# Weight sums formed by adding DMAs in DRAM, a new order at the layer's end, and channel sums on halves and quarters of the array

### Which function is being tuned?

```python
for l in range(DEPTH_2):
    h = rms_norm(x, pre_norm_g[l])
    proj = h @ w_in[l]
    (a_val, a_glu, a_gate, b_q, b_f, b_i, b_gate,
     c_xbc, c_dt, c_z, d_cq, d_ckv, d_kr, d_gate) = jnp.split(proj, split_at, axis=-1)
    y_a = conformer_conv_branch(...)   # conv, layer_norm, silu, product, gate
    y_b = hgrn2_branch(...)            # gated recurrence, rms_norm per head of 64, gate
    y_c = ssd_branch(...)              # state space, rms_norm per group of 128, gate
    y_d = mla_branch(...)              # rms_norm of cq (256) and ckv (128), attention, gate
    y = jnp.concatenate([y_a, y_b, y_c, y_d], axis=-1) @ w_out[l]
    x = x + rms_norm(y, post_norm_g[l])
```

### Which lines change?

GpSimd issues 84 DMAs that write the weight sums to a tensor in DRAM, by copies and by transfers that add, from the first feed-forward gate on; the ring then loads the sums as blocks of their own, and VectorE no longer forms them. The signs of some sums are turned for that. The four `side_sum` go to the start of the layer. The order of the first output pair's products and of the last gate, which is now done in two halves of the positions, is changed. `d_sums` and `c_sums` use 64 columns of ones, and `b_diag` and `b_sums` quarters of 64 x 64, so that results for different channels stand in different halves of a bank; they are read by two instructions where one read them before.

```diff
+PRODUCTS = (0, 1, 2, 3, 5, 4, 6)
+USE = {j: PRODUCTS for j in PAIRS}
+USE[NPROJ] = (0, 3, 4, 5, 2, 1, 6)
+OUT_ORDER = [(g, x) for g in range(2) for x in USE[NPROJ + 2 * g]]
...
+                for k, (j, y) in enumerate(LOADS):
+                    if l == 0 and (j, y) == (PAIRS[0], 1):
+                        sp.wait_ge(SEMS["w_sums"], 16 * NSUMS)
+                    load(LAYER0 + NLOADS * l + k, load_source(l, j, y))
...
                 def late(j, *products):
-                        if x == 2:
-                            slot(r1)
-                            pe.wait_ge(*n("sa_ready", 2 if j == 22 else 1))
-                        if x == 5:
+                        y, z = place_of(j, x)
+                        if z == 0:
+                            slot(ring_at(l, j, y))
+                        if (j, x) == (PAIRS[0], 2):
                             pe.wait_ge(*n("sa_ready"))
...
                 def d_sums():
-                    for b in range(2):
-                        ins = mm(bank(2), c("ones"), SQD[:, b, :], start=(b == 0), stop=(b == 1))
-                    ins.then_inc(SEMS["ba2"], 1)
-                    take(3)
-                    mm(bank(3), c("ones"), SQD[:, 2, :], start=True, stop=True).then_inc(SEMS["ba3"], 1)
+                    half_ones = c("ones", 0, 64)
+                    mm(bank(2)[0:64], half_ones, SQD[:, 0, :], start=True, stop=False)
+                    mm(bank(2)[64:128], half_ones, SQD[:, 2, :], start=True, stop=True)
+                    mm(bank(2)[0:64], half_ones, SQD[:, 1, :], start=False, stop=True).then_inc(SEMS["ba2"], 1)
...
+                def head_sums(src, b0, who):
+                    low, high = slice(0, 64), slice(64, 128)
+                    take(b0)
+                    take(b0 + 1)
+                    for rows, cc, b, o in ((low, 0, b0, low), (high, 0, b0 + 1, high), (low, 1, b0, high), (high, 1, b0 + 1, low)):
+                        ins = mm(bank(b)[o], c("ones")[rows, 0:64], src[rows, cc, :], start=True, stop=True)
+                        if cc:
+                            ins.then_inc(SEMS[f"{who}{b}"], 1)
...
                 def b_diag():
                     pe.wait_ge(*n("b_mul"))
-                    for cc in range(2):
-                        take(6 + cc)
-                        mm(bank(6 + cc), c("pair64"), MB[:, cc, :], start=True, stop=True).then_inc(SEMS[f"bd{6 + cc}"], 1)
+                    head_sums(MB, 6, "bd")
...
                 def b_sums():
                     pe.wait_ge(*n("b_tok"))
+                    head_sums(SQB, 4, "ba")
...
                 def c_sums():
                     pe.wait_ge(*n("c_tok"))
+                    take(4)
                     for g in range(2):
+                        ins = mm(bank(4)[64 * g:64 * g + 64], c("ones", 0, 64), SQC[:, g, :], start=True, stop=True)
+                    ins.then_inc(SEMS["ba4"], 1)
...
-                late(26, 2, 3, 5, 4)
+                late(26, 2, 3)
                 c_sums()
-                late(26, 6)
+                late(26, 5, 4, 6)
...
# ScalarE
-                late(26, 3, 5, 4)
+                late(26, 3)
                 log_exp()
+                late(26, 5)
+                full(4)
                 for g in range(2):
-                    full(4 + g)
-                    released(af(RC[:, g, :], bank(4 + g), ACT.Ln, bias=epsc[:, 0:1], scale=1.0 / P), 4 + g)
+                    for rows in (slice(0, 64), slice(64, 128)):
+                        ins = af(RC[rows, g, :], bank(4)[64 * g:64 * g + 64], ACT.Ln, bias=epsc[rows, 0:1], scale=1.0 / P)
+                released(ins, 4)
+                late(26, 4)
                 step(act.drain())
                 af(RC[:, :, :], RC[:, :, :], ACT.Exp, scale=-0.5).then_inc(SEMS["c_act"], 1)
                 nc.scalar.preload_act_table_set("exp_and_others")
+                late_gate(26, HF[1])
                 late(26, 6)
-                late_gate(26)
-                log_exp()
...
                 for g, x in OUT_ORDER:
                     out_copied(g, x)
+                    if (g, x) == (0, 0):
+                        late_gate(26, HF[0])
+                    if (g, x) == (0, 3):
+                        log_exp()
...
# GpSimd
+            pool.wait_ge(SEMS["ffg"], 1)
...
+            for l, j in pairs:
+                a11, a12, a21, a22 = weight_blocks(l, j)
+                for x, src in ((3, a21), (2, a11), (5, a21), (4, a12)):
+                    sum_step(l, j, x, src)
...
+            pool.wait_ge(SEMS["w_sums"], 16 * sums[0])
+            for l, j in pairs:
+                a11, a12, a21, a22 = weight_blocks(l, j)
+                sum_step(l, j, 3, a22, accum_op=ALU.add)
+                sum_step(l, j, 5, a11, accum_op=ALU.add)
+            pool.wait_ge(SEMS["w_sums"], 16 * sums[0])
+            for l, j in pairs:
+                sum_step(l, j, 2, sum_block(l, j, 3), accum_op=ALU.add)
+            pool.wait_ge(SEMS["w_sums"], 16 * sums[0])
+            for l, j in pairs:
+                sum_step(l, j, 4, sum_block(l, j, 2), accum_op=ALU.add)
...
# VectorE
+                for x in range(4):
+                    side_sum(x)
                 gated(0)
...
-                weight_sum(22, 0)
                 xs(3)
-                weight_sum(22, 1)
...
                 join()
                 out_side(0)
-                out_weight(0, 0)
                 late_add(26, 0)
-                out_weight(0, 1)
                 c_end()
+                a_end(HF[1])
                 late_add(26, 1)
-                a_end()
                 join()
+                out_side(2)
                 out_side(1)
-                out_side(2)
+                a_end(HF[0])
+                join()
                 out_side(3)
-                out_weight(1, 0)
-                out_weight(1, 1)
                 out_add(0, 0)
```

More of the change, by code:

```diff
@@ L119, with place_of, layer_loads @@
 LATE_DST = {22: 26, 24: 24, 26: 22}
-LATE_ORDER = (0, 1, 2, 3, 5, 4, 6)
-OUT_ORDER = [(0, 0), (0, 3), (1, 0), (0, 1), (0, 2), (0, 4), (0, 5), (0, 6), (1, 3), (1, 1), (1, 2), (1, 4), (1, 5), (1, 6)]
+PAIRS = LATE + (NPROJ, NPROJ + 2)
+PRODUCTS = (0, 1, 2, 3, 5, 4, 6)
+USE = {j: PRODUCTS for j in PAIRS}
+USE[NPROJ] = (0, 3, 4, 5, 2, 1, 6)
+OUT_ORDER = [(g, x) for g in range(2) for x in USE[NPROJ + 2 * g]]
+def place_of(j, x):
+    return divmod(USE[j].index(x), 2)
+def layer_loads():
+    loads = []
+    for j in range(NPROJ + KD):
+        if j in PAIRS:
+            loads += [(j, y) for y in range(4)]
+        elif j - 1 not in PAIRS:
+            loads.append((j, 0))
+    return loads
+LOADS = layer_loads()
+NLOADS = len(LOADS)
+LOAD_AT = {key: k for k, key in enumerate(LOADS)}
+NSUMS = LAYERS * (8 * len(PAIRS) + 2)
 def in_bank(l, j):
@@ L387, in build, with ring_at, weight_blocks, sum_block @@
         SIDE = X[:].rearrange("p a b -> p (a b)")[:, 0:4096].rearrange("p (x a b) -> p x a b", x=4, a=4)
-        LATE_W = {22: (PJ2[:, 22, :], PJ2[:, 23, :], PJ2[:, 19, :]), 24: (CA[:, 0, :], CA[:, 1, :], PJ2[:, 16, :]),
-                  26: (PJ2[:, 19, :], R[:, 0:SEQ], POSF[:, :])}
         LATE_GT = {j: GT[0 if j == 24 else 1] for j in LATE}
+        GATE_GT = {22: GT[1], 24: GT[0], 26: GT[0]}
         OSIDE = SC[:, 0:4096].rearrange("p (x a b) -> p x a b", x=4, a=4)
         YLO, YHI = PJ2[:, 24:28, :], PJ2[:, 20:24, :]
-        OUT_W = [(PJ2[:, 12, :], PJ2[:, 13, :], PJ2[:, 16, :]), (PJ2[:, 14, :], PJ2[:, 15, :], PJ2[:, 17, :])]
         OUT_Z = [PJ2[:, 8:10, :], PJ2[:, 10:12, :]]
         LAYER0 = a["wst"].shape[0] - LAYERS * (NPROJ + KD)
+        def ring_at(l, j, y=0):
+            return (LAYER0 + NLOADS * l + LOAD_AT[j, y]) % WSLOTS
+        def weight_blocks(l, j):
+            w0, w1 = (a["wst"][LAYER0 + (NPROJ + KD) * l + j + x] for x in range(2))
+            return w0[:, 0:512], w0[:, 512:1024], w1[:, 0:512], w1[:, 512:1024]
+        def sum_block(l, j, x):
+            y, z = place_of(j, x)
+            return a["wsum"][l, PAIRS.index(j), y, :, 512 * z:512 * z + 512]
+        def load_source(l, j, y):
+            slot_ = a["wst"][LAYER0 + (NPROJ + KD) * l + j]
+            if j not in PAIRS or USE[j][2 * y:2 * y + 2] == (0, 1):
+                return slot_
+            if y == 3:
+                return weight_blocks(l, j)[3]
+            return a["wsum"][l, PAIRS.index(j), y]
+        def pair_block(l, j, x):
+            y, z = place_of(j, x)
+            return ring[:, ring_at(l, j, y), 512 * z:512 * z + 512]
         def bank(b):
@@ L424, in _, with load @@
             w = a["wst"]
-            def load(k):
+            def load(k, src=None):
                 if k >= WSLOTS:
                     sp.wait_ge(*n(f"w_free{k % WSLOTS}"))
-                sp.dma_start(ring[:, k % WSLOTS, :], w[k]).then_inc(SEMS[f"w_ready{k % WSLOTS}"], 16)
+                src = w[k] if src is None else src
+                sp.dma_start(ring[:, k % WSLOTS, 0:src.shape[1]], src).then_inc(SEMS[f"w_ready{k % WSLOTS}"], 16)
             n.base["w_free3"] = 1
@@ L451, in _ @@
```

(151 more changed lines are left out.)

65 lines of the change are left out of this document (21 added, 44 removed).

### Where does the old version spend its time?

The page is one execution under the profiler, slowest core; times in us unless marked ns, Lnnn a source line. Parts: engine busy times, 40 slices in busy tenths (PEclk is TensorE's granted clock), DMA queues, the critical chain, the costliest instruction groups (busy, mean ns, idle before and its releaser), DMA issues.

```text
span 1481.8 us, 19050 instructions
## 1 busy us (share of the span) xinstructions
PE 1459.8 (99%) x7324; PEld 1106.2 (75%) x7324; DVE 963.4 (65%) x1709; ACT 456.2 (31%) x950; POOL 43.6 (3%) x40
## 2 busy tenths in 40 slices
PE   9999999999999999999999999999999999999997
PEld 6886777888888888888888854555878845556875
DVE  6849477623778666777634257778784476877864
ACT  3674544430121111111100142233543342243442
POOL 0252000000000000000000000000000000000000
PEclk9999999999999999999999999999999999999999
DMA  5211111142113222222222232112132312111132
GB/s 218 86 43 58 57 58 58 58 162 86 71 58 115 85 86 86 85 86 86 85 86 95 73 118 71 43 58 72 44 127 87 115 57 71 43 58 43 58 123 77
DMA packets 38297, 120.10 MB, mean 81 GB/s; under 512 B 4000, under 2 KB 8352, under 8 KB 37696
## 3 DMA queue, kind: packets, MB, share of 16 engines
q1 hardware_dynamic: 37872, 116.66, 22.5%
q0 software_dynamic: 336, 2.23, 0.4%
HBM read 112.58 MB, written 6.29 MB: 80 GB/s over the span
## 4 chain that ended last, share of the span: by engine, by line
PE 91%; DVE 6%; DVEq 1%; issue 1%; ACT 1%; DMA 0%; SPq 0%; ACTq 0%
PE PS L865 21%; PE PS L962 16%; PE PS L932 9%; PE PS L685 5%; PE PS L536 5%; PE PS L1234 4%; PE PS L809 4%; PE PS L1411 3%; PE PS L990 3%; PE PS L1387 3%; PE PS L525 2%; PE PS L641 2%; PE PS L1033 1%; PE PS L1081 1%; PE PS L1049 1%; PE PS L779 1%
## 5 line engine op out<-in xcount | busy, mean ns | idle before, releaser
L962 PE MATMUL PS<-HN,ring 128*128 128x512 f32 x576 | 258.0, 595 | 0.0
L962 PEld LDWEIGHTS PS<-HN,ring 128*128 128x128 f32 x576 | 107.1, 190 | 120.9 <-issue 118.6
L865 PE MATMUL PS<-SC 128*128 128x257 f32 x624 | 144.0, 380 | 1.7 <-DVEq L2221 1.6
L1746 ACT ACTIVATE SC<-PS 128x257 f32<-128x257 f32 x60 | 23.1, 384 | 371.4 <-PE PS L865 292.3
L865 PEld LDWEIGHTS PS<-SC 128*128 128x128 f32 x624 | 118.2, 190 | 19.5 <-DVEq L2221 2.5
L2857 DVE SCALAR_TENSOR_TENSOR SC<-SC 128x512 f32<-128x512 f32 x120 | 90.1, 751 | 6.0 <-DVE SC L2840 1.0
L865 PE MATMUL PS<-HN,ring 128*128 128x257 f32 x352 | 79.8, 380 | 0.0
L865 PEld LDWEIGHTS PS<-HN,ring 128*128 128x128 f32 x352 | 66.8, 190 | 9.5
L536 PE MATMUL PS<-HN,ring 128*128 128x257 f32 (+1 forms) x320 | 71.6, 383 | 0.0
L536 PEld LDWEIGHTS PS<-HN,ring 128*128 128x128 f32 x320 | 60.4, 190 | 10.1 <-issue 1.0
L1234 PE MATMUL PS<-HN,ring 128*128 128x256 f32 x256 | 56.4, 380 | 0.0
(11 more groups left out here) (582 smaller groups left out, 2657.0 us busy)
## 6 DMA issues: line engine op xcount, KB each, us to landing
ring<-wst SPq DMA_DIRECT2D x188, 512.0 KB, 3.3
outT<-X SPq DMA_DIRECT2D x18, 256.0 KB, 4.4
X<-xT SPq DMA_DIRECT2D x16, 264.0 KB, 5.7
X<-outT SPq DMA_DIRECT2D x16, 256.0 KB, 5.0
V<-small POOLq DMA_DIRECT2D x2, 1024.0 KB, 7.1
outT<-X SPq DMA_DIRECT2D x4, 384.0 KB, 2.6
V<-s5w SPq DMA_DIRECT2D x1, 1280.0 KB, 10.5
consts<-cst SPq DMA_DIRECT2D x1, 1236.0 KB, 13.1
```

Source lines behind the costliest of these rows:

```text
L865: ins = mm(PS[at % 8 // 2][:, at % 2, 0:257], left[:, b * P:b * P + P], right[:, b, :], start=(b == 0), stop=(b == 3))
L962: ins = mm(bank(b), ring[:, r, i * P:i * P + P], HN[:, i, 0:SEQ], start=(i == 0), stop=(i == KD - 1))
```

### What were the times without the change?

| what | value |
|---|---|
| median of three runs | 1483.83 us (1483.76 to 1484.14) |
| the profiled execution's own time | 1483.91 us |
| span of its trace | 1481.8 us |
| PE busy | 1459.8 us (99%) |
| DVE busy | 963.4 us (65%) |
| ACT busy | 456.2 us (31%) |
| POOL busy | 43.6 us (3%) |
| DMA traffic | 120.10 MB, mean 81 GB/s |
| chain that ended last | PE 91%, DVE 6% |

### What was predicted before the run?

TensorE was taken to bound the kernel in the two layers. From 1483.8 us, 7.4 us of channel sums came off and 1.9 us lost at the layer's end went back on: 1478.3 us, between 1473 and 1483.5 us.

### Faster or slower?

The kernel needs nearly the same time, 0.14% more.

The changed kernel takes 1486.47 us (median of 20 runs, 1485.25 to 1488.8) where the kernel before takes 1484.51 us in the same series (1483.72 to 1485.58): a ratio of 1.0014, 95% interval 1.0008 to 1.002. It is slower by about 2 us, and its runs spread over 3.6 us where those of before spread over 1.9 us. The profiled execution took 1485.49 us, the second fastest of the 20; its span is 1483.7 us.

A forecast was written before the change was run, and what follows sets the result against it.

The forecast's parts named there:

- the 1505 us: Strongest way to end slower: adding DMAs run one after another, past the first late products, with adds slower than plain loads.
- the longer list of loads: Loads of the ring, with the weight sums as added blocks: should be hidden by the ring, no cost given.
- The sums on parts of the array: TensorE's channel sums in the two layers: 3.7 us less a layer, 7.4 us in two.
- The query and key sums: Channel sums in each layer: their third product, 0.86 us, hides beside the others.
- The sums over heads for the second norm, The diagonal sums over heads: One of three pairs of whole sums in each layer: should fall from 1.90 to about 0.95 us.
- The sums at the layer's end: Last channel sum, feeding the root and gate: its gain of 0.95 us a layer is eaten, 1.9 us in two.
- the two extra logarithms: ScalarE's added reads of the halves at the layer's end: two such instructions take 1.26 us now, so ScalarE gains that much.
- the weight sums' leaving VectorE: Weight sums taken off VectorE: gives little by itself, as no wait of TensorE is put down to them.
- The waits on ScalarE's bank copies: TensorE's waits in the out products for accumulator banks ScalarE has not yet copied: 4.9 us, expected to stay.
- The four side sums: Moved to the layer's start, where VectorE should be idle; no cost given.
- The adds: Among 84 sum DMAs from 447 us on; one after another at 7.1 us they would take 596 us, to 1043 us.

### Why was the prediction wrong?

Forecast were 1478.3 us, between 1473 and 1483.5 us and 5.5 us faster than before; measured are 1486.47 us, 2 us slower.

**The main cause is the burst of DRAM copies in the feed-forward stage.** GpSimd issues 44 copies of 256 KB within 23 us from 447 us on. They share the DMA engines with the ring's weight loads, whose median landing time goes from 3.7 to 9.9 us. The loads are issued about 11 us before they are read, and in three pairs the later one takes 12.1 to 12.9 us. Three times TensorE has to wait for a block, 3.8 us in all. After the longest of these waits, 2.16 us, its granted clock falls to 0.50, so that the next group of 16 products takes 5.39 instead of 3.63 us. By the timelines 6.2 us are lost between 440 and 506 us: 3.8 in the waits, 1.8 in the slow group and the rest in the distances between the starts of the groups beside them. With the same transfers issued two at a time and nothing else changed (the paced kernel) it took 1480.04 us, and without any of the transfers 1479.8 us: the loss is gone.

The Trainium skill says on its page "DMA: Bandwidth & Descriptors", section "Issuing engines are not separate DMA queues", that transfers started by the scalar, sync or gpsimd engine run on the same 16 DMA engines and interleave. The trace agrees: beside GpSimd's copies SP's loads take 2.7 times as long (9.9 against 3.7 us).

**The step that failed.** The prediction priced the sum DMAs only by their end: if they ran one after another they might finish after the first layer needs them. They did not; the last group of them was issued at 570 us, and the first load of a sum is issued at 1020 us (no row gives the 1505 us that it named for the case that they did). What was left out is their cost while they run. The prediction said that the ring would hide the longer list of loads, and never asked what else would be in the DMA queues between 447 and 570 us. The average DMA share of that stage, 0.24 before, looked like ample room; the burst of 11.5 MB (44 x 256 KB) keeps the engines near full until about 490 us and makes a load take longer than the 11 us that the ring gives it.

**The sums on parts of the array were mis-sized.** Predicted was that sums on halves and quarters of the array take 0.86 + 3 x 0.95 = 3.7 us a layer off TensorE, of which 0.95 us would be lost again at the layer's end. That is 2.8 us a layer net; measured are 2.0 us, and that holds gains of other parts of the change.

- The query and key sums (`d_sums`): 0.71 us a layer (2.58 to 1.87 us) for 0.86 predicted. Right in kind.
- The sums over heads for the second norm (`b_sums`): 0.69 us for 0.95. The products themselves went from 1.90 to 1.02 us, so concurrent quarters do work. On its page "TensorEngine Tiling (Array Packing)", section "Key Properties", the Trainium skill says that tiles work independently of each other; the 1.02 us agrees.
- The diagonal sums over heads (`b_diag`): 0.03 us in the first layer and 0.36 us in the second for 0.95, by a run of the paced kernel with these sums on the whole array again. TensorE went from 1.88 to 1.09 us there and then waited for VectorE, whose chain (a score, three taps, the weighing that frees a bank) runs beside it and was not shortened: in the first layer the product behind came 0.10 us sooner. Before, the trace showed hardly a wait there, because the product filled the time: no wait is not the same as being on the path.
- The sums at the layer's end (`c_sums`): the prediction expected the two extra logarithms to eat the gain. They cost more than it. With whole sums and two logarithms (1.27 us for 2.77) in the paced kernel the layer's end was 1.10 us shorter, 49.89 instead of 50.99 us, and the kernel 2.15 us faster, at 1477.89 us.

**What was underrated on the other side.** The prediction gave no gain to the weight sums' leaving VectorE and to the new order at the layer's end. With the whole sums there, the stage from the state products to the last four output blocks takes 49.89 us where before it took 51.72: 1.8 us a layer from the rest of the change in that stage, since the sums are then as before. TensorE's waits for bank copies fall by 1.55 us a layer in that kernel (4.9 to 1.8 us in two). Whether the order, the gate in two halves or VectorE's lighter load brings it was not tried apart.

**Luck.** With the copies paced, the kernel comes within 2 us of the forecast of 1478.3 us, and 4.8 of the 5.5 us are there (1484.85 us before in that series). That does not bear the sum out. The four sums on parts of the array together brought 0.3 us in the first layer and 0.7 us in the second, where 2.8 us were forecast, and most of the rest came from what the forecast put at nothing.

**What held.** The waits on ScalarE's bank copies stay, 4.9 us before and 4.5 us after, but only because the four half logarithms take back what the rest of the change had won. The four side sums at the layer's start cost next to nothing: in both layers they fill a time in which VectorE had stood idle (8.11 us before, 1.32 us after), and VectorE's next work begins 14.7 instead of 14.6 us after the stage's start. The adds finished in time.

### What carries over to other kernels?

Work put on the DMA queues "for free" in a stage where they stand idle on average still has to be paced. Compare how long a prefetch takes to land beside the burst with how early it is issued, here 12 to 13 us against 11 us; a second burst that filled the engines as much but left the loads at 10.5 us cost TensorE nothing. A wait after every two transfers turned a loss of 2 us here into a gain of nearly 5 us. Before counting a shortened product as gained, look for the chain that runs beside it: where the next product waits for another engine that the shortening does not reach, the gain turns into a wait. Splitting a result over halves of the partitions took nearly half of TensorE's time off a sum here (1.88 to 1.08 us) but doubled the instructions that read it (1.27 to 2.77 us), and where the reader was the engine that set the end, the kernel lost.

### What did the runs show of the hardware?

A logarithm over 64 partitions and 512 columns takes as long as one over 128: four halves took 2.77 us (0.69 us each), two whole ones 1.27 us (0.63 us each). A single wait of 2.16 us was followed by a fall of the granted clock to 0.50 that cost another 1.8 us (5.39 against 3.63 us for one group); the wait of 1.31 us 15 us earlier was followed by a group of 3.71 us. Copies of 256 KB within DRAM land in 3.6 us (median) when two are in flight beside the ring, and in 14.6 us in the burst of 44.
